# A decoder layer on eight cores: of the last 24 weight loads at most four under way

**Trace summary.** How to read it: one execution, slowest core, us unless ns; L and a number is a source line. 1 busy time by engine, 2 the same in 40 slices (tenths; PEclk the granted TensorE clock), 3 DMA queues, 4 the chain that set the end, 5 groups by cost and what they waited for, 6 DMA issues and landing times.

```text
span 217.8 us, 2863 instructions; the slowest of 8 cores (216.2 to 217.8 us)
## 1 busy us (share of the span) xinstructions
PE 195.6 (90%) x1053; PEld 112.1 (51%) x1053; DVE 73.7 (34%) x160; ACT 71.2 (33%) x142; POOL 52.5 (24%) x61
## 2 busy tenths in 40 slices
PE   3499989999999998999999889479999999999760
PEld 0499878899997667434344354233333343332120
DVE  0788583976469124226323130320000020000013
ACT  4457459566371238332242850020212111000000
POOL 1588685495469342100000000000000000000000
PEclk9999999999999999999999999959999999999995
DMA  7899999999999999999999999999999999999401
GB/s 156 232 306 304 312 290 341 312 329 319 299 326 314 314 349 333 318 341 273 305 346 308 324 306 330 308 319 337 332 340 330 341 339 317 316 348 311 166 11 50
DMA packets 20216, 64.53 MB, mean 296 GB/s; under 512 B 2405, under 2 KB 2791, under 8 KB 20202
## 3 DMA queue, kind: packets, MB, share of 16 engines
q1 hardware_dynamic: 19896, 64.20, 91.9%
q10 hardware_dynamic: 306, 0.15, 0.2%
HBM read 64.08 MB, written 0.26 MB: 295 GB/s over the span
## 4 chain that ended last, share of the span: by engine, by line
PE 69%; DMA 14%; SPq 6%; ACT 4%; DVE 3%; issue 2%; DVEq 0%; ACTq 0%
PE bank L927 33%; PE bank L883 19%; DMA late_raw_loads_of_values<-in_w_ff 8%; DMA raw_loads<-in_w_in 5%; SPq L399 5%; PE bank L1062 3%; PE bank L878 3%; PE bank L1072 2%; PE bank L1086 1%; PE bank L1128 1%; PE bank L1155 1%; DVE bn_statistics L801 1%; ACT kv_then_probabilities L559 1%; PE bank L1056 1%; ACT L559 1%
## 5 line engine op out<-in xcount | busy, mean ns | idle before, releaser
L423 POOL TENSOR_TENSOR weight_parts<-raw_loads,weight_parts 128x389 fp32r<-128x389 f32 (+2 forms) x25 | 33.2, 1329 | 20.5 <-DVE weight_parts L679 11.4
L883 PE MATMUL bank<-weight_parts,x_t 128*128 128x288 f32 (+1 forms) x168 | 32.7, 353 | 1.3 <-DVE weight_parts L669 1.3
L883 PEld LDWEIGHTS bank<-weight_parts,x_t 128*128 128x128 f32 x168 | 29.2, 205 | 4.3 <-DVE weight_parts L669 1.6
L475 ACT ACTIVATE weight_parts<-raw_loads 128x928 fp32r<-128x928 f32 (+2 forms) x25 | 21.2, 861 | 14.9 <-DMA raw_loads<-in_w_in 11.0
L669 DVE TENSOR_TENSOR weight_parts<-raw_loads,weight_parts 128x635 fp32r<-128x635 f32 (+2 forms) x25 | 18.4, 735 | 8.1 <-ACT weight_parts L475 8.1
L883 PE MATMUL bank<-x_t,weight_parts 128*128 128x384 f32 x96 | 18.1, 336 | 0.0
L883 PEld LDWEIGHTS bank<-x_t,weight_parts 128*128 128x128 f32 x96 | 17.0, 188 | 0.7
L927 PE MATMUL bank<-raw_loads,hidden_t 128*64 128x512 f32 x60 | 14.6, 604 | 1.8 <-DMA raw_loads<-in_w_ff 1.8
L927 PE MATMUL bank<-raw_loads,x_own 128*64 128x512 f32 x64 | 16.1, 608 | 0.0
L927 PE MATMUL bank<-raw_loads,h_t 128*64 128x512 f32 x68 | 15.2, 594 | 0.0
L679 DVE CAST weight_parts<-raw_loads 128x96 fp32r<-128x96 f32 x25 | 13.5, 539 | 3.8 <-DMA raw_loads<-in_w_in 2.3
(11 more groups left out here) (177 smaller groups left out, 255.5 us busy)
## 6 DMA issues: line engine op xcount, KB each, us to landing
raw_loads<-in_w_ff SPq DMA_DIRECT2D x32, 512.0 KB, 19.8
raw_loads<-in_w_in SPq DMA_DIRECT2D x24, 512.0 KB, 18.0
late_raw_loads_of_ring<-in_w_ff SPq DMA_DIRECT2D x19, 512.0 KB, 18.6
raw_loads<-in_w_in SPq DMA_DIRECT2D x8, 336.0 KB, 9.8
late_raw_loads_of_ring<-in_w_out SPq DMA_DIRECT2D x5, 512.0 KB, 11.6
late_raw_loads_of_values<-in_w_ff SPq DMA_DIRECT2D x5, 512.0 KB, 20.0
raw_loads<-in_x_t SPq DMA_DIRECT2D x8, 256.0 KB, 9.3
raw_loads<-in_w_in SPq DMA_DIRECT2D x8, 256.0 KB, 11.0
```

Of the source, the lines that this page charges most:

```text
L423: nc.gpsimd.tensor_tensor(lo[:, 0:c], src[:, 0:c], high[:, 0:c].bitcast(F32), ALU.subtract).then_inc(w_low_pool, 1)
L475: ins = nc.scalar.activation(high[:, c:], src[:, c:], copy)
L883: ins = nc.tensor.matmul(out_, stationary(s), moving(m), start=first and n == 0, stop=last and n == 2)
```

**Old kernel.**

| | us |
|---|---|
| time before, median of 3 runs | 220.71 (219.04 to 237.92) |
| the profiled execution's own time | 219.62 |
| its span on the slowest core | 217.8 |
| spans of the eight cores | 216.2 to 217.8 |
| PE (TensorE matmul) busy | 195.6 (90%) |
| DMA queue of the loads, share of 16 DMA engines | 91.9% |
| read from HBM per core | 64.08 MB, 295 GB/s over the span |
| tiles of `w_ff` from issue to landing, median | 18.6 to 20.9 |

**Task.**

```python
D_MODEL, SEQ, D_FF = 1024, 512, 4096   # float32 throughout

def hybrid_layer(x, w_in, ...):
    proj = x @ w_in
    ...                       # two causal attentions, y_a and y_b, gates g
    mixed = (g[:, :, 0] * y_a + g[:, :, 1] * y_b) @ w_out
    h = layer_norm(ALPHA * x + mixed, ln1_g, ln1_b)
    f = jnp.square(jax.nn.relu(h @ w_ff1)) @ w_ff2
    return layer_norm(ALPHA * h + f, ln2_g, ln2_b)
```

**Patch.** Before each of the last 24 loads is issued, SyncE waits until the load four places ahead of it has landed whole (all 16 increments of its semaphore). The other waits, the places and the order stay.

```diff
+FLIGHT, LAST_LOADS = 4, 24
...
             for n, u in enumerate(LOADS):
+
+                if n >= len(LOADS) - LAST_LOADS:
+                    sp.wait_ge(raw_in[SLOT[n - FLIGHT]], RAW_COUNT[LOADS[n - FLIGHT]])
                 if BEFORE[n] in SN:
                     sp.wait_ge(w_low, SN[BEFORE[n]] + 1)
                     sp.wait_ge(w_low_pool, SN[BEFORE[n]] + 1)
```

**Predicted.** Two limits ran close together: TensorE, busy without a gap, and the weight stream at 348 GB/s. An earlier last landing, with the tail unchanged, summed to 0.5 to 2 us off 220.7: 219.4 us, range 216.9 to 223.5 us.

**Outcome.** The kernel now needs 0.9% more time.

| | before | changed |
|---|---|---|
| median of 21 runs each, all executions | 220.01 us | 222.87 us |
| ratio, changed to before | | 1.009 (95% interval 1.0061 to 1.0119) |
| the profiled execution's own time | 219.62 | 220.17 |
| its span on the slowest core | 217.8 | 218.3 |
| spans of its eight cores | 216.2 to 217.8 | 215.4 to 218.3 |

A forecast was written before the change was run, and what follows sets the result against it.

The forecast's parts named there:

- The limit: End of the second MLP matrix: TensorE waits 0.18 to 0.58 us for each tile; the last lands at 209.64 us.
- the picture of the engines: Last landings: most DMA engines done by about 203 us, one or a few behind; the change limits drift to four loads.
- The step that failed: Last 24 loads: leaders lose perhaps 3 to 4 us near 154 us, yet the last landing comes at 208 to 209 us.
- three queued tiles, 3.8 us: At each new issue: three loads still queued, 3.8 us or more of work, so the laggard should not starve.
- The rival named for the slower side: Notice, issue and start outlast three queued loads; stream down a tenth in last 40 us, near 225 us; over 2% slower: 0.13.

**Why the time rose by 0.9% where a small gain was forecast.**

**The limit was right, the picture of the engines only in part.** The forecast named the last landings as what TensorE waits for at the end, and that held in both kernels. It took most DMA engines to be done by about 203 us and a few to be behind. In fact the 16 shares of the last weight tile, one for each DMA engine, land on core 1 spread between 199.35 and 209.64 us, with six of them there by 203.05 us and the middle at 204.14 us. With at most four loads under way they do land within 1.15 us of one another there, as levelling was meant to do.

**The step that failed: that levelling the engines is worth more than it costs, with the last tile landed at 208 to 209 us.** The cost was put at 3 to 4 us of idle leaders, in total. In a later profiled execution of the changed kernel, with its 24 waits at four loads under way, the middle share of the last tile landed at 209.43 us on the mean of the eight cores. With the limit at eight loads, which showed no pause, it was 204.03 us on the same chip. The stream thus lost 5.4 us, and the gap from the middle share to the last, which levelling was to close, shrank by 4.0 us, from 4.8 to 0.8. The last tile landed at 210.24 us instead of 208.79. (In the shortest execution of the changed kernel the stream lost 3.3 us against the kernel before and the gap shrank by 3.5 us, so the loss varies.) What the runs show behind this has three parts.

1. *The pause itself, the main cause.* The first wait stops the issue until the slowest engine has its share of a tile whose fastest share landed 7 to 11 us before. The leaders run out of work: on average over the cores the stream at 165 to 170 us falls from 333 GB/s to 221 with all 24 waits and to 234 with the first alone. With this one pause alone, and the other 23 waits left out, the kernel took 1.0085 (1.0055 to 1.0114) of the time before, and the slowest core 219.36 us instead of 217.65, on the same chip where all 24 waits gave 1.0125 and 220.00 (three executions). So the pause alone makes 1.71 of the 2.35 us, about 0.6 of it in the mean core and 1.1 in a wider spread of the cores. It cost 2.8 us of stream for the mean core, up to 180 us; the gap from the middle share to the last shrank from 4.76 us (eight under way, same chip) to 2.23 us, a gain of 2.5 us. The two about cancel: the last tile landed at 208.75 us on the mean core, against 208.79. The slowest engine, the laggard, had its help before the change too, at the end, where its tiles came 1.26 us apart while the other engines were done. The change moved this help forward and added nothing that the mean core could keep.

2. *The rate was taken to hold after the pause, and it did not.* The forecast let three queued tiles, 3.8 us, cover the next issue. With 24 waits the stream at 185 to 200 us was 310 GB/s, against 337 with the pause alone and 326 with eight under way, and landings came 1.63 to 1.71 us apart, against 1.52 to 1.62 with eight under way. Packets of 4 KB take 159 ns in most cases in every kernel; what grew is the share of those of 800 ns and more, from under 1% to 1.7% in that stretch. What such packets can be, the trace of the changed kernel shows where engines have just run dry: after a load issued at 165.78 us, twelve packets that start between 166.75 and 166.99 us take 649 to 884 ns instead of 159. That the long packets of the later stretch are restarts too is inferred from this, not shown packet by packet. First packets count as busy in the DMA share, so a share of 1.00 can stand beside 256 GB/s. On the mean core the 23 further waits cost 1.03 us; in the time their cost is not separated from noise, as the intervals of 1.0085 and 1.0125 overlap. With two under way landings came about 2.3 us apart. How much of the loss at four falls to the short queue as such, and how much to waiting for the slowest engine, stays open: no run here waits for fewer than all 16 increments.

3. *The forecast treated one core as all eight.* The cores reach the pause with different laggards, so it hits them unequally. With one pause, in one execution, core 0 kept 332 GB/s through it and ended at 214.4 us; core 1 fell to 109 GB/s and ended at 218.2 us. In the shortest execution of the changed kernel the three cores that kept 278 to 328 GB/s at 165 to 170 us ended at 215.4 to 215.5 us, and the five with 191 to 233 GB/s at 217.4 to 218.3 us. The slowest core stood 1.38 us above the mean before, 2.48 with one pause and 2.09 with all waits. Of the 2.35 us lost by the change, 1.65 are the mean core and 0.70 this wider spread. What a core with little pause gains is worth nothing while another pays, because the metric is the slowest core.

**The rival named for the slower side** (the stream down by a tenth for 40 us, near 225 us) had the size of the loss in the stream: at 160 to 200 us the eight cores averaged 294 GB/s with 24 waits and 330 with eight under way, 11% less. Four fifths of the missing bytes fell before 180 us, around the pause, and not evenly as the rival had them. The time came to 222.87 us in the median of all executions and not near 225, because levelling gave a part back, which the rival left out. That this time lies inside the forecast's range, which went up to 223.5 us, is owed to the range's width: the direction was wrong.

**That a short queue is all that matters** falls as well: with one pause and no limit behind it the kernel still took 1.0085 of the time. **A limit of eight** showed no pause, and the time was the same within the interval (1.002, 0.999 to 1.0051), but the 16 shares of the last tile still ended 6 us apart. So no limit tried here levels the engines without paying for it.

**What to carry to other kernels.**

DMA engines that finish early look like a reserve at the end of a kernel. But here, where the stream was the limit, holding the leaders back only moved the laggard's free run forward and paid for it with dry queues; count the bytes that nobody moves during the wait, not only the spread that it closes. Before limiting how many loads are under way, compare the limit with the spread between the first and the last of the 16 increments of one load: here a limit shorter than this spread (four tiles, 6 us, against 7 to 12 us) began with a stall, and one above or near it (eight tiles, 12 us) cost nothing that could be measured. And where the metric is the slowest of several cores, price a change on the spread of the cores too.

**What the runs showed of the hardware that was not expected.**

- The 16 DMA engines of a core drift apart as it streams. Before the change the 16 increments of the first tile of the MLP's weights came 2 to 6 us apart, and those of tile 4 of `w_ff2`, 36 tiles later, 7 to 12 us, on the eight cores.
- A DMA share near 1 is no proof of full rate: 256 GB/s and 348 GB/s both stand beside a share of 0.98 to 1.00. Packets just after a dry spell took up to 884 ns, against 159 ns in a running queue, and they count as busy.
- The same kernel ran at a granted clock of 0.81 from about 155 us on one chip (before: a median of 230.99 us) and at 1.00 on another (219.28 us). On the first, a change in the stream that costs 0.85% on the second measured 0.9993.
- Eight cores that stream together moved 326 to 332 GB/s each at 165 to 199 us before the change (packets of 4 KB). The Trainium skill, HBM Reference, section Specifications (TRN2), has about 358 GB/s for each core when both of a pair stream; these averages stay a little below it.
